# Scores' weight built beside the cross-attention's tiles, the convolution's last tap on another engine, and casts in other places

## What was changed

- The scores' weight: its 32 steps (four 128x128x128 matmuls each) are made two per tile of the cross-attention, through one PSUM bank `pM`, copied by ScalarE and VectorE in turn into a staging buffer of its own, and stored during stage C. To have the bank, the transposes of the normalised tile and of the probabilities share `pT`.
- The convolution's last tap: from an activation on ScalarE to a `tensor_scalar` on VectorE.
- The casts: in stage A 12 of expert tables (24 before) and none of weights (five before); in stage B all five weight casts and 24 of tables (18 before); 8 in stage C; 20 in the last stage (22 before), 10 of them beside the experts' stream.
- `iota_t` is made before the first scatter instead of before the loop.

```diff
@@ pool_a
                     if b >= 4:
-                        casts(2 * (b - 4), 2 * (b - 3))
-                    if 7 <= b < 12:
-                        cast_w(b - 7)
+                        casts(b - 4, b - 3)
@@ act_a
-                        if real(r + 1):
-                            conv0(r + 1, c)
@@ dve_a, taps(b, c0)
+                    for i in range(2):
+                        c = c0 + i
+                        w = SM_CW + c * 4
+                        dve.wait_ge(S["xl"], 4 * b + c + 1)
+                        dve.tensor_scalar(out=xc[b % 2][:, c, :], in0=xl[:, c, 3:3 + BA], scalar1=smalls[:, w + 3:w + 4],
+                                          scalar2=smalls[:, SM_CB + c:SM_CB + c + 1], op0=ALU.mult, op1=ALU.add).then_inc(S["c0"], 1)
@@ pool_b
                     if m >= 2:
-                        casts(24 + 6 * (m - 2), 24 + 6 * (m - 1))
+                        if m == 2:
+                            for i in range(5):
+                                cast_w(i)
+                        casts((12, 15, 25)[m - 2], (15, 25, 36)[m - 2])
@@ pool_m
+                    pool.wait_ge(S["wo2_in"], 16)
+                    casts(36, 44)
@@ stage_c
             pT = ps(p2, "pT2", [128, 8, 128], BF16)
+            pM = ps(p2, "pM2", [128, 512], F32)
             pS = ps2(p2, "pS2", [128, 4, 256], F32)
-            pPT = ps(p2, "pPT2", [128, 8, 128], BF16)
@@ pe_c
                 def turn(t):
                     pe.wait_ge(S["cPn"], t + 1)
+                    pe.wait_ge(S["hT"], N0 + min(t + 2, NTILE - 1) + 1)
                     if t >= 1:
                         pe.wait_ge(S["cPTc"], t)
...
-                steps([(2, lambda t: norm_T(N0 + t, pT, 1)), (1, scores), (0, turn), (-1, out)])
+                def turn_h(t):
+                    if t >= 3:
+                        pe.wait_ge(S["cPTc"], t - 2)
+                    norm_T(N0 + t, pT, 1)
+
+                def combine(t):
...
+                    for w in (2 * t, 2 * t + 1):
+                        og, kc = divmod(w, 8)
+                        if w >= 1:
+                            pe.wait_ge(S["wcA" if w % 2 else "wcV"], (w + 1) // 2)
+                        for j in range(4):
+                            o = 4 * og + j
+                            m = pe.matmul(pM[:, j * 128:(j + 1) * 128], lhsT=wq[:, o, kc * 128:(kc + 1) * 128], rhs=skb[:, o, :],
+                                          start=True, stop=True)
+                        m.then_inc(S["wcm"], 1)
+                        yield
+
+                def tile_steps():
+                    for i in range(-4, NTILE + 2):
+                        mine = combine(i) if 0 <= i < NTILE else iter(())
+                        for lead, f in ((2, turn_h), (1, scores), (0, turn), (-1, out)):
+                            if 0 <= i + lead < NTILE:
+                                f(i + lead)
+                            if lead in (1, -1):
+                                next(mine, None)
@@ act_c
-                steps([(2, turned_h), (3, lambda t: norm_rstd(N0 + t)), (1, soft), (0, turned_P)])
+                steps([(2, turned_h), (3, lambda t: norm_rstd(N0 + t)), (1, soft), (0, combined), (0, turned_P)])
@@ dve_c
-                       (3, lambda t: norm_xs(N0 + t, x_res[:, t, :])), (-1, add)])
+                       (3, lambda t: norm_xs(N0 + t, x_res[:, t, :])), (-1, add), (0, combined)])
@@ pool_l
-                cast_next()
-                cast_next()
...
-                        if s - base(T) in (2, 8, 14):
+                        if s - base(T) == 8:
...
-                    if chunk_of.get(s, 99) < 32 and chunk_of[s] % 4 == 0:
+                    if chunk_of.get(s, 99) < 32 and chunk_of[s] % 6 == 0:
                         pool.wait_ge(S["rg"], chunk_of[s] + 1)
                         cast_next()
+                    if s in range(4, 74, 7):
+                        pool.wait_ge(S["psA"], s)
+                        cast_next()
@@ pe_l, act_l, dve_l, sp_l
-                wc_pe()
-                wc_act()
-                wc_dve()
-                wc_sp()
```

More of the change, by code:

```diff
@@ L344, in gate @@
                                    ).then_inc(S["th"], 1)
[L346 to L355, removed]
                 for r in range(-3, NB + 1):
@@ L430, in taps @@
                 def taps(b, c0):
+                    if c0 == 0 and b >= 2:
+                        dve.wait_ge(S["ww"], b - 1)
+                        dve.wait_ge(S["hst"], b - 1)
+                        if own(b - 2):
+                            dve.wait_ge(S["ya"], b - 1 - NPB)
+                    for i in range(2):
[4 more added lines that the diff above has]
+                                          scalar2=smalls[:, SM_CB + c:SM_CB + c + 1], op0=ALU.mult, op1=ALU.add).then_inc(S["c0"], 1)
                     for j in range(3):
@@ L936, in stage_c @@
             mx, nm, rs, ri = (sb2(p2, "c_" + q, [128, 4], F32) for q in ("mx", "nm", "rs", "ri"))
+            wq = uv[:, 0:16, :]
+            skb = uv[:, 16:18, :].rearrange("p a (b n) -> p (a b) n", b=8)
+            stg = sb2(p2, "stg", [128, 2, 8, 256], BF16)
             pT = ps(p2, "pT2", [128, 8, 128], BF16)
+            pM = ps(p2, "pM2", [128, 512], F32)
             pS = ps2(p2, "pS2", [128, 4, 256], F32)
-            pPT = ps(p2, "pPT2", [128, 8, 128], BF16)
             pO = ps2(p2, "pO2", [128, 512], F32)
@@ L963, in turn @@
                     for c in range(8):
-                        m = pe.transpose(out=pPT[:, c, :], in_=P[t % 2][:, c // 2, (c % 2) * 128:(c % 2) * 128 + 128], identity=ident_b[:])
+                        m = pe.transpose(out=pT[:, c, :], in_=P[t % 2][:, c // 2, (c % 2) * 128:(c % 2) * 128 + 128], identity=ident_b[:])
                     m.then_inc(S["cPT"], 1)
@@ L973, in out @@
                                  ).then_inc(S["cO"], 1)
-                steps([(2, lambda t: norm_T(N0 + t, pT, 1)), (1, scores), (0, turn), (-1, out)])
+                def turn_h(t):
[3 more added lines that the diff above has]
+                def combine(t):
+                    if t == 0:
+                        pe.wait_ge(S["wqry_in"], 16)
+                        pe.wait_ge(S["sk_in"], 16)
+                    for w in (2 * t, 2 * t + 1):
[16 more added lines that the diff above has]
+                                next(mine, None)
+                tile_steps()
             def act_c():
@@ L996, in turned_P, with combined @@
                         act.wait_ge(S["cO"], 2 * (t - 1))
-                    act.activation(out=PT[t % 2][:], in_=pPT[:], func=AF.Copy).then_inc(S["cPTc"], 1)
-                steps([(2, turned_h), (3, lambda t: norm_rstd(N0 + t)), (1, soft), (0, turned_P)])
+                    act.activation(out=PT[t % 2][:], in_=pT[:], func=AF.Copy).then_inc(S["cPTc"], 1)
+                def combined(t):
+                    w = 2 * t
+                    og, kc = divmod(w, 8)
+                    act.wait_ge(S["wcm"], w + 1)
+                    if og >= 2:
+                        act.wait_ge(S["wcd%d" % (og % 2)], 32)
+                    act.activation(out=stg[og % 2][:, :, kc, :], in_=pM[:].rearrange("p (two n) -> p two n", two=2), func=AF.Copy
+                                   ).then_inc(S["wcA"], 1)
+                steps([(2, turned_h), (3, lambda t: norm_rstd(N0 + t)), (1, soft), (0, combined), (0, turned_P)])
             def dve_c():
@@ L1017, in top, with combined @@
                     dve.tensor_scalar(out=nm[t % 2][:], in0=mx[t % 2][:], scalar1=-0.0625, scalar2=None, op0=ALU.mult).then_inc(S["cnm"], 1)
+                def combined(t):
+                    w = 2 * t + 1
+                    og, kc = divmod(w, 8)
+                    dve.wait_ge(S["wcm"], w + 1)
+                    if og >= 2:
+                        dve.wait_ge(S["wcd%d" % (og % 2)], 32)
+                    dve.tensor_copy(out=stg[og % 2][:, :, kc, :], in_=pM[:].rearrange("p (two n) -> p two n", two=2)).then_inc(S["wcV"], 1)
                 def add(t):
@@ L1031, in sp_c @@
                     sp.dma_start(out=x2_d[t], in_=x_res[:, t, :]).then_inc(S["x2"], 16)
+                    if t % 4 == 3:
+                        og = t // 4
+                        sp.wait_ge(S["wcA"], 4 * og + 4)
+                        sp.wait_ge(S["wcV"], 4 * og + 4)
+                        for i in range(2):
+                            sp.dma_start(out=wc_d[2 * og + i], in_=stg[og % 2][:, i].rearrange("p k n -> p (k n)")).then_inc(S["wcd%d" % (og % 2)], 16)
             pe_c()
@@ L1036, in stage_c @@
             sp_c()
-            all_wait([("xoC", 2 * NTILE), ("cPTc", NTILE), ("hT", N0 + NTILE), ("x2", 16 * NTILE)])
+            all_wait([("xoC", 2 * NTILE), ("cPTc", NTILE), ("hT", N0 + NTILE), ("x2", 16 * NTILE),
+                      ("wcd0", 64), ("wcd1", 64)])
         def stage_def(pa, uv):
@@ L1064, in stage_def @@
             ur, vr = uv[:, 0:8, :], uv[:, 8:24, :]
-            wq = uv[:, 0:16, :]
```

(31 more changed lines are left out.)

## What the kernel has to compute

```python
hn = rmsnorm(x)
x_lru, gate, q, k, v = split(hn @ w_in)
xc = causal_depthwise_conv(x_lru, width=4) + conv_b            # four taps
r, i = sigmoid(xc @ gate_a + b_a), sigmoid(xc @ gate_x + b_x)  # block-diagonal
log_a = -8 * r * softplus(-lam)
h = scan(a=exp(log_a), b=sqrt(-expm1(2*log_a)) * i * xc)       # over positions
y_a = h * gelu(gate)
y_b = chunk_attention(q, k, v, rel_bias)                       # own chunk and 8 before
x = x + concat(rmsnorm(y_a), rmsnorm(y_b)) @ w_out
x = x + memory_cross_attention(rmsnorm(x), rmsnorm(mem))       # 4 heads, 256 tokens
# PEER: 8 heads, 128 x 128 product keys, 16 of 16384 experts per head
sc = (rmsnorm(x) @ w_query) @ sub_keys
idx, g = top16_of_pairs(top16(sc[0]), top16(sc[1])), softmax
x = x + sum_k g_k * gelu(h . expert_u[idx_k]) * expert_v[idx_k]
return rmsnorm(x)
```

## Baseline

| | before |
|---|---|
| median of 3 runs | 3663.28 us (3657.65 to 3798.69) |
| profiled execution, its own time | 3650.7 us |
| its span, slowest core | 3649.2 us (cores 3616.6 to 3649.2) |
| PE busy | 2953.8 us (81%) |
| DVE busy | 2483.1 us (68%) |
| ACT busy | 1454.0 us (40%) |
| GpSimd's DMA queue (q0) | 135.01 MB, 27.0% of 16 engines' span |
| shares of the chain that ended last | PE 67%, DVE 10%, DMA 8%, issue 7%, ACT 6% |

### One profiled run, no edit

One profiled execution on the slowest core, in us unless ns is written; L12 is line 12 of the kernel. 1 busy time (PEld: TensorE's weight loads), 2 busy tenths in 40 slices (PEclk: granted clock), 3 DMA queues, 4 the chain that ended last, 5 costly groups with the idle time before them and its releaser, 6 DMA issues.

```text
span 3649.2 us, 53440 instructions; the slowest of 8 cores (3616.6 to 3649.2 us)
## 1 busy us (share of the span) xinstructions
PE 2953.8 (81%) x15960; PEld 1537.6 (42%) x15960; DVE 2483.1 (68%) x6081; ACT 1454.0 (40%) x2376; POOL 93.6 (3%) x155
## 2 busy tenths in 40 slices
PE   5443364998687333599999999999999999999998
PEld 1111122455443222344456544456554456544443
DVE  5776474566464588768887678887678887643334
ACT  4666474577353113523234333234433234331111
POOL 1000000000000000000000000000000000000000
PEclk8666676999798565599999999999999999999999
DMA  9999934993323899986656686766696666675663
GB/s 129 132 116 116 122 46 77 163 114 58 121 76 112 204 164 189 190 265 219 224 196 214 222 280 224 222 196 209 215 298 225 195 198 208 212 244 180 194 198 116
DMA packets 365958, 646.15 MB, mean 177 GB/s; under 512 B 12656, under 2 KB 143984, under 8 KB 356720
## 3 DMA queue, kind: packets, MB, share of 16 engines
q1 hardware_dynamic: 294352, 440.61, 38.5%
q0 software_dynamic: 62112, 135.01, 27.0%
q10 hardware_dynamic: 9216, 67.11, 5.0%
HBM read 664.45 MB, written 167.77 MB: 228 GB/s over the span
## 4 chain that ended last, share of the span: by engine, by line
PE 67%; DVE 10%; DMA 8%; issue 7%; ACT 6%; another core or an unknown queue 1%; DVEq 0%; SPq 0%; ACTq 0%; POOL 0%; POOLq 0%
PE ps_pO L177 23%; PE ps_pA L177 22%; PE ps_pQ L1364 6%; PE ps_pjb L177 4%; PE ps_pQ L177 3%; DMA sb_wcr<-wc_scratch 3%; DVE sb_x_res L473 2%; DMA wd_scratch<-sb_Wst 2%; PE ps_pS L177 2%; PE ps_pj L177 1%; PE ps_pss L177 1%; DVE sb_x_res L466 1%; PE ps_pPT L638 1%; ACT sb_x_res L372 1%
## 5 line engine op out<-in xcount | busy, mean ns | idle before, releaser
L177 PE MATMUL ps_pA<-sb_hfT,sb_uv 128*128 128x512 bf16 x4096 | 976.4, 382 | 2.5 <-DMA sb_uv<-ub_scratch 2.5
L177 PE MATMUL ps_pO<-sb_uv,sb_gw 128*128 128x512 bf16 x4096 | 969.0, 380 | 0.0
L1398 ACT ACTIVATE sb_ge<-ps_pA 128x512 f32<-128x512 f32 x512 | 305.7, 598 | 1117.7 <-PE ps_pA L177 1105.1
L1605 DVE TENSOR_TENSOR sb_gw<-sb_ge,sb_wsl 128x512 bf16<-128x512 f32 x512 | 352.4, 689 | 501.2 <-ACT sb_ge L1398 363.2
L177 PEld LDWEIGHTS ps_pA<-sb_hfT,sb_uv 128*128 128x128 bf16 x4096 | 405.5, 99 | 468.2 <-issue 12.6
L177 PEld LDWEIGHTS ps_pO<-sb_uv,sb_gw 128*128 128x128 bf16 x4096 | 403.5, 99 | 448.3 <-issue 1.9
L1617 DVE TENSOR_TENSOR sb_acc<-ps_pO,sb_acc 128x512 f32<-128x512 f32 x512 | 349.4, 682 | 88.5 <-PE ps_pO L177 83.9
L1364 PE MATMUL ps_pQ<-sb_tix,sb_sc 128*128 128x128 bf16 x2048 | 283.0, 295 | 120.5 <-DVE sb_tix L1664 62.6
L1413 ACT ACTIVATE sb_Wst<-ps_pQ 128x512 bf16<-128x512 f32 x512 | 277.8, 596 | 242.7 <-PE ps_pQ L1364 208.7
L1364 PEld LDWEIGHTS ps_pQ<-sb_tix,sb_sc 128*128 128x128 bf16 x2048 | 225.5, 117 | 187.1 <-issue 141.4
L305 PE MATMUL ps_pg<-sb_xcb,sb_gbd 128*128 128x512 bf16 x128 | 69.0, 591 | 277.9 <-ACT sb_x_res L343 140.7
(11 more groups left out here) (229 smaller groups left out, 3307.4 us busy)
## 6 DMA issues: line engine op xcount, KB each, us to landing
sb_uv<-ub_scratch SPq DMA_DIRECT2D x256, 512.0 KB, 6.2
sb_uv<-vb_scratch SPq DMA_DIRECT2D x128, 1024.0 KB, 8.0
sb_wcr<-wc_scratch SPq DMA_DIRECT2D x64, 1024.0 KB, 7.5
wd_scratch<-sb_Wst ACTq DMA_DIRECT2D x64, 1024.0 KB, 6.8
sb_wsl<-wd_scratch SPq DMA_DIRECT2D x64, 1024.0 KB, 12.0
ub_scratch<-uT POOLq DMA_DIRECT2D x32, 1024.0 KB, 51.2
vb_scratch<-ev POOLq DMA_DIRECT2D x32, 1024.0 KB, 58.9
sb_xT<-xT POOLq DMA_DIRECT2D x16, 1024.0 KB, 41.6
```

The source lines that it names most:

```text
L177: m = pe.matmul(out_ap, lhsT=l, rhs=r, start=(i == 0), stop=(i == n - 1))
L1398: act.activation(out=ge[n % 3][:], in_=pA[n % 2][:], func=AF.Gelu_apprx_tanh).then_inc(S["ge"], 1)
L1605: dve.tensor_tensor(out=gw[r % 2][:, i, :].rearrange("p (g t) -> p g t", g=16), in0=ge[n % 3][:].rearrange("p (g t) -> p g t", g=16), in1= ...
```

## Expected

The prediction took queues and waits, not any engine, to bound the kernel where the change acts. Its terms, -45 - 55 - 39 - 35 + 16 + 10 + 60 = -88 us, gave 3575 us, between 3505 and 3635.

## Timing with the edit

The edit cost 0.73% of the run time.

In the first measurement the changed kernel took 3687.12, 3690.49 and 3684.13 us, the kernel before 3663.28 and 3657.65 us: a ratio of 1.0073, 95% interval 1.0044 to 1.0102. In a second measurement the ratio was 1.0031 (0.9986 to 1.0076). So the change brought nothing and cost up to 1%, where 3575 us had been forecast. Executions in which the cores of one die ran at a lower clock are left out of every comparison.

A forecast was written before the change was run, and what follows sets the result against it.

The forecast's parts named there:

- The four gains: Recurrent stage's queue waits -45 us and blocks closing up -55, scores' weight -39, fewer casts before the experts' stream -35.
- The three prices: Cross-attention's shared bank waits and matmuls +16 us, ten casts beside the stream +10, attention stage's stall +60.
- a stall in the attention stage (stage B): Attention stage: 12 MB of weight casts and three expert casts delay block 3's input tile; 60 us of stall.
- ten casts beside the experts' stream: Experts' stream: ten casts run later beside it may cost 10 us.
- the cross-attention (stage C): Cross-attention: TensorE busy 40.00 of 40 us, so 32 steps cost 14 us, with the shared bank's waits 16 us.
- Two waits of 45 us that would go: Recurrent stage: waits of 11.07 and 34.06 us where five weight casts queue ahead of the next input tile; -45 us.
- 55 us by which the blocks close up: Recurrent stage: with the last tap on VectorE, ScalarE and the gates no longer wait behind VectorE's evictions; 55 us back.
- The scores' weight out of its own stretch: Stretch from 1166.67 to 1205.45 us: making the scores' weight in the cross-attention instead removes 39 us.
- fewer casts in the selection and scatter: Before the experts' stream: twelve casts fewer leave more transfer time to the weight and scatter rounds; about 35 us gained.
- The prediction's own way to the other side: Whole kernel: stall 120 us, last tap brings none of the 55 back, shared bank stalls each tile; about 3700 us.

## Afterwards

### Why the prediction was wrong

The forecast was 3575 us, from -88 us in seven terms; in the profiled executions the span moved by +36.5 us. The four gains came nearly to their sizes in sum. The three prices were far too small: 60 us for a stall in the attention stage (stage B), 10 us for ten casts beside the experts' stream, 16 us for the cross-attention (stage C), of which the last also had the wrong mechanism.

**The main cause: 12 MB of weight casts ahead of stage B's input tiles.** After the change the five weight casts and three table casts stand in GpSimd's queue before the input tile of block 3, and ten more table casts before that of block 4. TensorE waited 81.2 us for the first and 31.9 us for the second, with the transfer engines' share at 1.04 and 1.05 for 112 and 118 GB/s. Stage B took 482.1 us, 365.9 before. With the weight casts alone issued in the recurrent stage (stage A) again, both waits were gone, stage B took 368.9 us and the kernel 3574.66 and 3582.51 us, 1.9% below the kernel before on the same chip (3639 to 3662 us), while the changed kernel was 0.3 and 0.7% above it in its two measurements.

The prediction named this wait and priced it at 60 us, by a tile wanted 140 us into the stage and landing near 200. It was wanted after 136 us (621.0 - 484.8) and landed after 217 (702.2 - 484.8), so the first wait was 81. The second wait wasn't in the sum at all: the ten casts behind the first tile were left out of it. Stage B cost 116 us, and this step failed by 56: 21 in the first wait, 32 in the second.

**The stream's ten casts.** They were priced at 10 us, a number drawn from no row. Measured: the stream's first quarter, from the first expert product to the first output store, took 629.2 us and 559.0 before, 70.2 us more. TensorE's idle time in it rose from 15 to 73 us: 33.1 us before an expert product whose table tile hadn't landed, 19.2 (5.7 before) before a scores' product whose weight tile hadn't, and 12.5 behind ScalarE. The other 12 us are matmuls that took longer, at a mean granted clock of 0.94 where it was 0.99. With the ten casts ahead of the stream again the quarter took 555.9 us, and the stretch before it 26 us more. The size is less certain than the cause: in three more profiles with the casts beside the stream the quarter took 613.3, 615.3 and 617.2 us, so they cost 54 to 73 us there, and 26 in the other place. This step failed by 60 us, or 44 at the least.

Before the change the share of the transfer engines in this quarter was 0.82, 0.71 and 0.69 in the first three windows of about 100 us. The Trainium skill, "DMA: Bandwidth & Descriptors", section "Issuing engines are not separate DMA queues", says that transfers of any issuing engine run on the same 16 engines and interleave. The trace agrees: from 1556 to 1588 us, in which the chain waits for a table tile, GpSimd's queue took 28.2% and the queue of the table loads 64.9% of the 16 engines' time. And 224 GB/s took a share of 0.88 with the casts, 223 GB/s a share of 0.68 without.

**The cross-attention.** The prediction added 14 us of matmuls for the scores' weight and 2 us for the waits of the PSUM bank that two transposes now share: +16. Measured +30.6, and made of other things. With the scores' weight out of the stage and the bank still shared, a tile took 9.09 us, 7.80 before, and the stage 17.5 us more than before: the transposes of the next tile wait until ScalarE has copied the probabilities out of the bank, which comes after the exponentials, so scores, maximum, exponentials and copy became one loop. The added matmuls then filled idle time of TensorE, and the 0.49 us copy on ScalarE lengthened the loop, to 9.57 us. The step that failed took a full TensorE (busy 40.00 of 40 us before) as still the limit after the change.

**Stage A.** Two waits of 45 us that would go, and 55 us by which the blocks close up once the convolution's last tap leaves ScalarE, were forecast as -100 us; measured -116.6. The tap costs VectorE 33.4 us in all (45 were put down), and the block went from 30.6 to 24.9 us. The two terms aren't separate, though: with the tap alone and all casts left in place the block was 25.0 us, but stage A gained only 13.4 us, for the long waits for input tiles rose from 45 to 99 us. With the table casts halved as well, and the weight casts left in stage A, the gain was 88.8 us (601.4 - 512.6). What the halved casts bring without the tap was not run. The weight casts' move itself brought 27.8 us there and cost 113.2 in stage B.

**The last stage's beginning.** The scores' weight out of its own stretch was forecast as -39 us, and the stretch lost 35.1; fewer casts in the selection and scatter were forecast as -35 us and gave -32.1. The first number is luck in part. With only the weight made in its own stretch again, that stretch took 35.1 us, not the 50.7 of before: 19.5 us are the weight's, the other 15.6 come from two casts taken out of the stretch and a constant made later. Set against the 30.6 us that stage C lost, the weight's move with its shared bank cost about 11 us, where a gain of 23 was forecast (-39 + 16). This is an estimate from single profiles, and it leaves aside eight casts that stage C got too.

**Together.** Actual minus forecast: stage B 56, the stream 60 and 3 more in the rest, stage C 15, last stage's beginning 7, stage A -17: 124 us, the distance from -88 to +36.5. With the weight casts back in stage A, the ten casts back ahead of the stream, and everything else of the change kept, the kernel took 3562.69 to 3568.75 us, 3.1% below the kernel before on that chip (0.9619 to 0.9770). That this is near the forecast of 3575 is no confirmation of it: it is another kernel, without the two placements whose prices were too small.

The prediction's own way to the other side had 120 us of stall, a bank that stalls each tile, a tap that brings nothing back, and 3700 us. The stall (113 us) and the bank came true, the tap did not.

### What to carry to other kernels

Work off the critical path that shares an ordered queue with tiles on it has a price: the time until the next needed tile, computed for every tile behind it and not for the first alone. Before moving transfers, look for a stretch where the queue runs empty because of the same change; here 12 MB left the recurrent stage just as its queue fell to 1 GB/s. And before two buffers are merged to save a PSUM bank, write down the loop that the merged buffer closes, through every engine: an engine that was 100% busy can stop being the limit.

### What the runs showed of the hardware

- Casting transfers (float32 to bf16) on GpSimd's queue moved 107 to 122 GB/s, counted as bytes by the profile, at a share of 1.02 to 1.05 of the 16 engines: 116 and 122 in windows of stage A before the change, 112, 107 and 118 in windows of stage B after it, in which hardly anything else was moved. In the stream with the ten casts ahead of it, where nearly all transfers are plain loads, a share of 0.88 carried 278 GB/s and one of 0.68 carried 223.
- An input tile of 1 MB on that queue landed 190.1 us after its issue behind the 15 MB of casts; the median of all input tiles of that run was 13.1 us.
- The same last tap, 128x512 in float32, took 813 ns as an activation on ScalarE and 563 ns as a `tensor_scalar` on VectorE, where a `scalar_tensor_tensor` of the same shape takes 742 ns. The Trainium skill, "VectorE: DVE Perf Modes", section "The perf-mode tier table (the rule you actually need)", gives float32 `tensor_scalar` in SBUF twice the rate of `tensor_tensor`, for 2048 elements. The trace has `tensor_scalar` faster than the two-tensor operation here, 563 to 742 ns, by less than that at 512 elements; the row doesn't name `scalar_tensor_tensor`.
